# Layer norm sums through TensorE's four column groups in two steps, and the first four weight units of each phase by token thirds

## The chip, the cores and the metric

The kernel runs on 1 core of one Trainium2 chip. The metric is the device time of one execution in microseconds, lower is better. The engines are TensorE (PE), VectorE (DVE), ScalarE (ACT), GpSimd (POOL) and SyncE (SP, which issues the loads). Each runs its own program in order and waits for the others by semaphores.

## What is computed

One step of a two-layer trunk in fp32: an S5 state-space layer and a short gated convolution, each followed by a causal ConvFFN, on 1024 prompt tokens and 8 sample tokens. Four layer norms lie between and behind these parts.

```python
def layer_norm(x, g, b):
    xf = x.astype(jnp.float32)
    mu = jnp.mean(xf, axis=-1, keepdims=True)
    var = jnp.mean(jnp.square(xf - mu), axis=-1, keepdims=True)
    return ((xf - mu) * lax.rsqrt(var + LN_EPS) * g.astype(jnp.float32) + b.astype(jnp.float32)).astype(x.dtype)

def conv_ffn(h, buf, w_up, conv_w, conv_b, w_down):
    up = h @ w_up
    conv_out, new_buf = causal_dwconv(up, buf, conv_w)
    conv_out = conv_out + conv_b
    val, gate = conv_out[..., :D_FF], conv_out[..., D_FF:]
    return (jax.nn.gelu(gate) * val) @ w_down, new_buf

def trunk(x, c, s5_re, s5_im, conv_buf, ffn_buf, p):
    ...
    for i in range(DEPTH):
        shift, scale, gate = mods[:, i, 0, 0], mods[:, i, 0, 1], mods[:, i, 0, 2]
        h = modulate(x, shift, scale)
        ...
        x = layer_norm(ALPHA * x + gate[:, None, :] * m, p['ln_g'][i, 0], p['ln_b'][i, 0])
        shift, scale, gate = mods[:, i, 1, 0], mods[:, i, 1, 1], mods[:, i, 1, 2]
        h = modulate(x, shift, scale)
        f, fb = conv_ffn(h, ffn_buf[i], p['ffn_w_up'][i], p['ffn_conv_w'][i], p['ffn_conv_b'][i], p['ffn_w_down'][i])
        new_ffn.append(fb)
        x = layer_norm(ALPHA * x + gate[:, None, :] * f, p['ln_g'][i, 1], p['ln_b'][i, 1])
```

The width is 1024, the hidden width 2816, so x is held as 8 chunks of 128 features by 1032 tokens. The norm's mean is a sum over features, that is over partitions.

## The kernel before

Everything is feature-major: a tile row is a feature, the free dimension is the 1032 tokens, cut into three **thirds** of 344 (`TH`). A product in fp32 is made of three fp32r products: weights and activations are split into a high and a low part (`WH`, `WL`; `HH`, `HL` for the normed and modulated h; `GH`, `GL` for the hidden rows), and each 128 x 128 block costs three matmuls of 344 columns.

**Weight units.** 188 units of 128 x 1024 weights are loaded by SP and split by POOL (`split_unit`, L439 and L441) into one of four slots. A unit's slot is free again when TensorE is done with the unit four before; the list `users` says which semaphore value that is. An **up unit** gives 128 output features: three thirds of 24 matmuls, each third into its own PSUM bank. A pair of down units gives 24 **down items** of six matmuls (third x output chunk).

**Phases.** Behind the S5 part and its GLU come three phases: phase 0 is the first FFN (4 up units a group, 11 groups), phase 1 the short convolution (6 up units, 4 groups), phase 2 the second FFN. Each phase begins with a layer norm: norm 0 follows the GLU, norms 1 and 2 follow the down items of the phase before, norm 3 ends the kernel. `hidden_phase` runs up units ahead of the pair of down units of the group before; the last two pairs of a phase run in `tail`, in an order written by hand, so that the norm can begin on third 0 of the tokens while TensorE still works on thirds 1 and 2. The items of `tail` are numbered 0 to 47 (a name of this text for `j + o`); item i needs the bank of an item three or four before taken by DVE (`tail_take`, L1747).

**The norm of one third** runs over four engines. TensorE sums X over its 8 chunks with a matrix of 1/1024 (`mean`; `ONES`), DVE subtracts the mean in two halves of four chunks (`center`, L1759), ACT squares the halves (L1186), TensorE sums the squares (`variance`), ACT takes the inverse root (L1196), DVE refines it (`newton`) and multiplies in halves (`scale`, L1775), ACT modulates each half and rounds it to `HH` (`modulate` L1207, `hi` L1217), DVE forms `HL` (`low`, L1795). The second `low` of third t raises `s_h`. POOL adds six of the eight chunks into `PS` for most means and two pairs of squares for some variances (`MADD`, `VADD`), so that TensorE needs 4 or 6 fp32 matmuls and not 8.

**Behind the norm.** `first_two` runs the first two units of a phase by thirds: third 0 as soon as `h` has it, with the variance of third 1 and both sums of third 2 between, then third 1, then third 2. Units 2 and 3 follow whole. ACT evicts no up bank before all of `h` is ready, since its rows share storage with the norm's scratch; in phase 1 it first stores the FFN states from `FB` and `STF` and waits for these stores before it reloads `CWF` and `STF`. POOL splits the four units of the phase as their slots come free, then waits for third 2 of `h` and runs `residual` (24 operations, L556: X becomes alpha times the normed x), then splits the fifth unit. `low`, the GLU's last rows and `residual` read and write SBUF alone.

## Time and profile before

| | |
|---|---|
| time, median of 3 runs | 2574.35 us (2573.57 to 2574.95) |
| profiled execution | 2575.94 us, its span 2573.7 us |
| mean granted TensorE clock | 0.977 |
| PE / DVE / POOL / ACT busy | 95% / 64% / 40% / 25% of the span |
| chain that ended last | PE 84%, DVE 7%, ACT 3% |
| matmuls | 15940 |

Times in the views are us from the start of the span. Busy time of PE is the union of overlapping matmuls: back to back, matmuls of 344 columns start 0.16 us apart and are shown 0.32 us long. A timeline row gives start, length, engine, line, operation, tiles and count, and in brackets the idle time before it with what ended it. Rows of several instructions are runs of the same form. PEclk is the granted clock as a share of 2.4 GHz, where 0.5 is the lower level of 1.2 GHz.

### The profile page before, as it was taken

The numbers are of one execution on the slowest core, as the hardware profiler recorded it, in microseconds if no ns is written. First come the engines' busy times: TensorE is split into PE (matmuls) and PEld (weight loads), VectorE is DVE, ScalarE is ACT, GpSimd is POOL, SyncE is SP. The second block draws the span as 40 slices with busy tenths as digits, with TensorE's granted clock in tenths as the row PEclk, the third lists the DMA queues.
The fourth block names the chain that finished last, engine by engine and source line by source line (L and its number), as shares of the span: only waits on it lengthen the run. The fifth ranks groups of instructions, "written<-read, shape, count | busy, mean of one in ns | idle before, by whom it ended". The sixth has DMA issues, their size and how long they took to land.

```text
span 2573.7 us, 39432 instructions
## 1 busy us (share of the span) xinstructions
PE 2444.9 (95%) x15940; PEld 2337.5 (91%) x15940; DVE 1641.2 (64%) x2224; ACT 643.2 (25%) x1255; POOL 1041.8 (40%) x526
## 2 busy tenths in 40 slices
PE   5897979998999999999999999998999999999996
PEld 2786879988999999999988999997999999999995
DVE  7785953366566666667775344657577666666675
ACT  2222531145222222222224101115322122212223
POOL 3323004455444444444434534343744344444430
PEclk8898989999999999999999999999999999999998
DMA  8687951110111111111111211110111111111102
GB/s 315 225 294 259 301 193 52 46 38 23 44 50 50 50 50 50 42 50 42 49 33 31 66 40 52 50 33 25 58 50 42 50 50 42 50 50 42 42 25 74
DMA packets 79070, 200.95 MB, mean 78 GB/s; under 512 B 27328, under 2 KB 35264, under 8 KB 77760
## 3 DMA queue, kind: packets, MB, share of 16 engines
q1 hardware_dynamic: 61952, 155.83, 17.8%
q10 hardware_dynamic: 16960, 42.80, 4.8%
q8 instruction: 125, 2.05, 0.3%
q14 instruction: 33, 0.27, 0.0%
HBM read 177.47 MB, written 21.14 MB: 77 GB/s over the span
## 4 chain that ended last, share of the span: by engine, by line
PE 84%; DVE 7%; ACT 3%; DMA 2%; DVEq 2%; issue 1%; ACTq 0%; POOL 0%; SPq 0%; POOLq 0%
PE bank L618 18%; PE bank L620 18%; PE bank L619 18%; PE bank L853 8%; PE bank L855 7%; PE bank L854 7%; DMA ADA<-in_wada 2%; PE bank L896 1%; PE bank L598 1%; PE bank L842 1%; PE bank L844 1%; PE bank L843 1%; ACT XRAW L1207 1%; PE bank L893 1%; DVE X L1775 1%
## 5 line engine op out<-in xcount | busy, mean ns | idle before, releaser
L618 PE MATMUL bank<-HH,WH 128*128 128x344 f32 x3024 | 974.2, 322 | 4.4 <-DVE HL L1644 3.6
L619 PE MATMUL bank<-HL,WH 128*128 128x344 f32 x3024 | 968.5, 320 | 0.0
L620 PE MATMUL bank<-HH,WL 128*128 128x344 f32 x3024 | 968.5, 320 | 0.0
L439 POOL TENSOR_TENSOR WH<-RAW,ZERO 128x1024 fp32r<-128x1024 f32 x188 | 381.5, 2029 | 1276.1 <-PE bank L620 696.1
L618 PEld LDWEIGHTS bank<-HH,WH 128*128 128x128 f32 x3024 | 570.4, 189 | 15.2 <-issue 9.0
L620 PEld LDWEIGHTS bank<-HH,WL 128*128 128x128 f32 x3024 | 570.6, 189 | 0.0
L619 PEld LDWEIGHTS bank<-HL,WH 128*128 128x128 f32 x3024 | 570.4, 189 | 0.0
L441 POOL TENSOR_TENSOR WL<-RAW,WH 128x1024 fp32r<-128x1024 f32 x188 | 532.7, 2833 | 14.7
L1723 DVE SCALAR_TENSOR_TENSOR X<-bank,MOD,X 128x344 f32<-128x344 f32 (+1 forms) x480 | 274.2, 571 | 343.2 <-PE bank L855 240.7
L853 PE MATMUL bank<-GH,WH 128*128 128x344 f32 x1248 | 407.9, 327 | 8.2 <-DVE X L1747 8.0
L855 PE MATMUL bank<-GH,WL 128*128 128x344 f32 x1248 | 400.3, 321 | 0.0
L854 PE MATMUL bank<-GL,WH 128*128 128x344 f32 x1248 | 399.9, 320 | 0.0
L853 PEld LDWEIGHTS bank<-GH,WH 128*128 128x128 f32 x1248 | 234.6, 188 | 23.4 <-DVE X L1747 7.0
L854 PEld LDWEIGHTS bank<-GL,WH 128*128 128x128 f32 x1248 | 235.4, 189 | 0.9
L1865 DVE SCALAR_TENSOR_TENSOR ROWS<-ROWS,CWF 128x1024 f32<-128x1024 f32 x88 | 190.8, 2168 | 70.4 <-ACT ROWS L1266 70.4
L855 PEld LDWEIGHTS bank<-GH,WL 128*128 128x128 f32 x1248 | 235.1, 188 | 0.0
L1273 ACT ACTIVATE ROWS<-ROWS 128x1032 f32<-128x1032 f32 x44 | 47.1, 1070 | 623.5 <-DVE ROWS L1871 623.5
L1266 ACT ACTIVATE ROWS<-bank,CWF 128x344 f32<-128x344 f32 x264 | 174.6, 661 | 0.0
L1262 ACT ACTIVATE ROWS<-bank 128x344 f32<-128x344 f32 x264 | 124.4, 471 | 165.6 <-PE bank L620 155.7
L1870 DVE SCALAR_TENSOR_TENSOR ROWS<-STF,CWF,ROWS 128x8 f32<-128x8 f32 x88 | 127.0, 1444 | 14.3 <-issue 12.7
L1866 DVE SCALAR_TENSOR_TENSOR ROWS<-STF,CWF,ROWS 128x8 f32<-128x8 f32 x88 | 134.4, 1527 | 0.0
L1854 DVE TENSOR_TENSOR GL<-ROWS,GH 128x1032 fp32r<-128x1032 f32 x52 | 91.5, 1759 | 55.5 <-ACT GH L1275 47.6
(309 smaller groups left out, 2286.4 us busy)
## 6 DMA issues: line engine op xcount, KB each, us to landing
RAW<-in_wstream SPq DMA_DIRECT2D x188, 512.0 KB, 3.3
ADA<-in_wada ACTq DMA_DIRECT2D x40, 1024.0 KB, 5.8
s_pack<-PKA SPq DMA_DIRECT2D x8, 1344.0 KB, 6.2
PKB<-s_pack SPq DMA_DIRECT2D x12, 512.0 KB, 5.5
PKB<-s_pack SPq DMA_DIRECT2D x8, 576.0 KB, 4.7
XRAW<-in_xT SPq DMA_DIRECT2D x8, 516.0 KB, 16.5
X<-in_xT SPq DMA_DIRECT2D x1, 4128.0 KB, 13.4
out_yT<-X SPq DMA_DIRECT2D x3, 1376.0 KB, 5.6
```

What stands on the lines that cost most here:

```text
L439: pool.tensor_tensor(WH[:, slot, :], RAW[:, slot % 2, :], bc(ZERO[:, :], [128, 1024]), ALU.add).then_inc(s_hi, 1)
L441: pool.tensor_tensor(WL[:, slot, :], RAW[:, slot % 2, :], WH[:, slot, :].bitcast(F32), ALU.subtract)\
L618: pe.matmul(o, wh, hh, start=k == 0, stop=False)
L619: pe.matmul(o, wh, hl, start=False, stop=False)
L620: m = pe.matmul(o, wl, hh, start=False, stop=k == KC - 1)
L853: pe.matmul(out, wh, gh, start=q == 0, stop=False)
L854: pe.matmul(out, wh, gl, start=False, stop=False)
L855: m = pe.matmul(out, wl, gh, start=False, stop=q == 1)
L1266: act.activation(Tr[:, TH * t:TH * (t + 1)], b[:, 0:TH], ACT.Identity, bias=cwr[:, bass.ds(row, 1), 3:4].rearrange("p a b -> p (a b)"), sc ...
L1723: stt(xo, b[:, 0:w], MOD[:, gsec + o, 0:1], xo, M, A).then_inc(s_dev, 1)
L1865: stt(Tr[:, 0:SEQ], Ur[:, 1:1 + SEQ], cw[1], Tr[:, 0:SEQ], M, A)
L1866: stt(Tr[:, SEQ:NT], st[1], cw[1], Tr[:, SEQ:NT], M, A)
```

## The change

1. **Sums in two steps.** `mean` and `variance` are replaced by a part and a sum each. The part multiplies the eight chunks by 32 columns of `ONES` and writes them to four 32-partition groups of one bank (two chunks a group); ACT copies the 128 x 344 partial to `PS` with a factor of 32 (`partial`); one full fp32 matmul over `PS` gives the sum. POOL's `mean_sum` and `square_sum` go.
2. **Four units by thirds.** `first_two` becomes `first_four`: units 0 to 3 run over third 0, then third 1, then third 2. Twelve thirds don't fit eight banks; the table `FB4` names the bank of each, and third 2 of unit q waits until ACT has taken `FREE4[q]` banks of the phase. The parts stand in the middle of a third (`between`). POOL's split of unit 4 to 7 waits for third 2 of units 0 to 3.
3. **Order.** In the tail, part and sum stand two down items apart, and the part of mean 1 before items 42 and 43. DVE centres third 1 between the takes of items 43 to 46, ahead of the second `low` of third 0; ACT copies the partial of mean 1 between the two halves of third 0. At norm 0 DVE takes the GLU rows of third 1 before it scales third 0. ACT modulates and rounds half by half in thirds 1 and 2, and `squares` of third 2 stands behind both halves of third 1; DVE's `low(1, 1)` stands before `newton(2)`.

The diff, cut to its core:

```diff
-        MADD = [(1, 1, 1)] + [(1, 1, 0)] * 3
-        VADD = [(1, 1, 0)] + [(1, 0, 0)] * 3
+        FB4 = [((0, 1, 0), (3, 4, 1), (2, 6, 3), (5, 7, 4))] + [((0, 2, 0), (3, 5, 2), (1, 6, 3), (4, 7, 5))] * 2
+        FREE4 = (1, 2, 4, 5)
...
-                    seq[0] = seq[1]
+                    seq[0:4] = [(s_up, 3 * up + 9 + i) for i in range(1, 5)]
...
-                mean_sum(li, 0)
-                square_sum(li, 0)
-                if li:
-                    straight(n, n + 2)
-                    mean_sum(li, 1)
...
-                straight(n + 2, n + 4)
+                straight(n, n + 4)
                 residual(li)
...
+            def mean_part(li, t):
+
                 if li == 0:
                     pe.wait_ge(s_row, 8 + 2 * t)
                 elif t < 2:
                     pe.wait_ge(s_dev, LD_[li] + 16 * t + 24 + 2)
                 else:
                     pe.wait_ge(s_xr, li + 1)
...
+                for k in (0, 2, 4, 6, 1, 3, 5, 7):
+                    g = k // 2
+                    m = pe.matmul(BK[VB[li][t]][32 * g:32 * (g + 1), 0:TH], ONES[:, 0:32], X[:, k, TH * t:TH * (t + 1)],
+                                  start=k % 2 == 0, stop=k % 2 == 1, skip_group_check=True)
+                m.then_inc(s_part, 1)
+
+            def mean_sum(li, t):
+
+                pe.wait_ge(s_pev, part_count(li, t, 0))
+                pe.matmul(BK[MB[li][t]][:, 0:TH], ONES[:, :], PS[:, 0, :], start=True, stop=True).then_inc(s_mean, 1)
+
+            def variance_part(li, t):
+
+                pe.wait_ge(s_cent, 2 * (3 * li + t) + 2)
+                for h in range(2):
+                    pe.wait_ge(s_sq, 2 * (3 * li + t) + h + 1)
+                    for k in (4 * h, 4 * h + 2, 4 * h + 1, 4 * h + 3):
...
-                mean(li, 0)
-                items(a, 24, 2, 4, 8)
+                mean_part(li, 0)
+                items(a, 24, 2, 4, 6)
+                mean_sum(li, 0)
+                items(a, 24, 2, 6, 8)
                 items(b, 32, 1, 0, 4)
-                variance(li, 0)
-                items(b, 32, 1, 4, 8)
-                items(b, 40, 2, 0, 6)
-                mean(li, 1)
-                items(b, 40, 2, 6, 8)
+                variance_part(li, 0)
+                items(b, 32, 1, 4, 6)
+                variance_sum(li, 0)
+                items(b, 32, 1, 6, 8)
+                items(b, 40, 2, 0, 2)
+                mean_part(li, 1)
+                items(b, 40, 2, 2, 4)
+                mean_sum(li, 1)
+                items(b, 40, 2, 4, 8)
...
-            def first_two(li, n0, u0):
+            def first_four(li, n0, u0):
 
                 pe.wait_ge(s_unit, n0 + 1)
                 for t in range(3):
                     pe.wait_ge(s_h, 3 * li + t + 1)
-                    if t == 2:
-                        pe.wait_ge(s_xn, 2 * (3 * li + 2))
-                    for q in range(2):
+                    for q in range(4):
                         pe.wait_ge(s_unit, n0 + q + 1)
-                        third(BK[3 * q + t][:, 0:TH], (n0 + q) % 4, t).then_inc(s_up, 1)
+                        if t == 1 and q == 2:
+                            pe.wait_ge(s_xn, 2 * (3 * li + 3))
+                        if t == 2:
+                            pe.wait_ge(s_ev, 3 * u0 + FREE4[q])
...
+                        if t == 1 and q == 0:
+                            between = lambda: variance_part(li, 2)
+                        third(BK[FB4[li][q][t]][:, 0:TH], (n0 + q) % 4, t, between).then_inc(s_up, 1)
...
+                def partial(t, var):
+                    act.wait_ge(s_part, 2 * (3 * li + t) + var + 1)
+                    b = BK[(VB, MB)[var][li][t]]
+                    act.activation(PS[:, var, :], b[:, 0:TH], ACT.Copy, scale=float(D // 32)).then_inc(s_pev, 1)
```

What it moves, on DVE in the tail before norm 1. A pair of FSA and X rows is the take of one item of third 2; L1795 before and L1807 after is `low`, L1759 before and L1771 after is `center`. Before, from the first `low` of third 0 on:

```order
985 L1795 TENSOR_TENSOR HL<-XRAW,HH 128x4x344 [waits half_h_hi_ready]
986 L1745 TENSOR_TENSOR FSA<-FSA,bank 128x8 [waits down_bank_done]
987 L1747 SCALAR_TENSOR_TENSOR X<-bank,MOD,X 128x336
988 L1745 TENSOR_TENSOR FSA<-FSA,bank 128x8 [waits down_bank_done]
989 L1747 SCALAR_TENSOR_TENSOR X<-bank,MOD,X 128x336
990 L1795 TENSOR_TENSOR HL<-XRAW,HH 128x4x344 [waits half_h_hi_ready]
991 L1759 TENSOR_TENSOR X<-X,bank 128x4x344 [waits mean_done]
992 L1759 TENSOR_TENSOR X<-X,bank 128x4x344
```

The same place after:

```order
984 L1807 TENSOR_TENSOR HL<-XRAW,HH 128x4x344 [waits half_h_hi_ready]
985 L1771 TENSOR_TENSOR X<-X,bank 128x4x344 [waits mean_done]
986 L1757 TENSOR_TENSOR FSA<-FSA,bank 128x8 [waits down_bank_done]
987 L1759 SCALAR_TENSOR_TENSOR X<-bank,MOD,X 128x336
988 L1771 TENSOR_TENSOR X<-X,bank 128x4x344 [waits mean_done]
989 L1757 TENSOR_TENSOR FSA<-FSA,bank 128x8 [waits down_bank_done]
990 L1759 SCALAR_TENSOR_TENSOR X<-bank,MOD,X 128x336
991 L1757 TENSOR_TENSOR FSA<-FSA,bank 128x8 [waits down_bank_done]
992 L1759 SCALAR_TENSOR_TENSOR X<-bank,MOD,X 128x336
993 L1807 TENSOR_TENSOR HL<-XRAW,HH 128x4x344 [waits half_h_hi_ready]
```

Both halves of `center` and one more take moved ahead of the second `low`, whose end lets TensorE begin the phase.

On PE, at the first third of phase 1. HH, HL, WH and WL rows are the up unit; ROWS with ONES is the variance of third 1, X with ONES the mean of third 2. Before, behind the whole third:

```order
6891 L844 MATMUL bank<-HH,WL 128x344
6892 L893 MATMUL bank<-ROWS,ONES 128x344 [waits half_squares_ready]
6893 L893 MATMUL bank<-ROWS,ONES 128x344 x3
6894 L896 MATMUL bank<-ROWS,ONES 128x344 [waits half_squares_ready]
6895 L896 MATMUL bank<-ROWS,ONES 128x344 x3
6896 L882 MATMUL bank<-X,ONES 128x344 [waits residual_ready]
6897 L882 MATMUL bank<-X,ONES 128x344 x7
6898 L842 MATMUL bank<-HH,WH 128x344 [waits unit_split]
```

After, in the middle of the third (above) and at its end (below):

```order
6878 L811 MATMUL bank<-HH,WL 128x344
6879 L862 MATMUL bank<-ROWS,ONES 32x344 [waits half_squares_ready,half_centered]
6880 L862 MATMUL bank<-ROWS,ONES 32x344 x3
6881 L862 MATMUL bank<-ROWS,ONES 32x344 [waits half_squares_ready]
6882 L862 MATMUL bank<-ROWS,ONES 32x344 x3
6883 L809 MATMUL bank<-HH,WH 128x344
```

```order
6894 L811 MATMUL bank<-HH,WL 128x344
6895 L869 MATMUL bank<-PS,ONES 128x344 [waits partial_sums_in_sbuf]
6896 L846 MATMUL bank<-X,ONES 32x344 [waits residual_ready]
6897 L846 MATMUL bank<-X,ONES 32x344 x7
6898 L809 MATMUL bank<-HH,WH 128x344 [waits unit_split]
```

The variance moved half a third forward, its sum stands behind the third, and the mean's sum (not shown) stands in the middle of the next one.

## Rows read from the trace of the kernel before

**Rows 1.** Part 1 of the page: engine, busy us, share, instructions

```profile
PE 2444.9 (95%) x15940; PEld 2337.5 (91%) x15940; DVE 1641.2 (64%) x2224; ACT 643.2 (25%) x1255; POOL 1041.8 (40%) x526
```

**Rows 2.** Waits of PE: line, what for, total us, times, longest

```profile
PE bank L842 <- DVE HL L1795: 16.6, 6, 5.4
```

**Rows 3.** PE timeline at the variance of third 0, norm 0: start, length

```profile
535.94 0.32 PE L844 MATMUL bank<-HH,WL 128*128 128x344 f32 x1
536.10 2.48 PE L896 MATMUL bank<-LN,ONES 128*128 128x344 f32 x8
538.41 1.32 PE L900 MATMUL bank<-LN,ONES 128*128 128x344 f32 x4
...
539.72 0.32 PE L843 MATMUL bank<-HL,WH 128*128 128x344 f32 x1
```

**Rows 4.** PE timeline at a product over four column groups of 256 columns

```profile
161.06 0.31 PE L620 MATMUL bank<-HH,WL 128*128 128x344 f32 x1
161.30 1.07 PE L598 MATMUL bank<-ADA,SCP 128*32 128x256 f32 x16
...
162.56 0.32 PE L619 MATMUL bank<-HL,WH 128*128 128x344 f32 x1
```

**Rows 5.** PE timeline at a product that fills one column group after another

```profile
156.56 0.67 PE L666 MATMUL bank<-PKA,BD 128*32 128x128 f32 x16 [0.40 <-ACT PKA L1080]
```

**Rows 6.** PE timeline around norm 1, first row norm 0; idle time in brackets

```profile
573.56 1.42 PE L882 MATMUL bank<-X,ONES 128*128 128x344 f32 x4 [2.27 <-DVE X L1695]
...
1325.65 1.32 PE L873 MATMUL bank<-PS,ONES 128*128 128x344 f32 x4
...
1344.07 0.40 PE L853 MATMUL bank<-GH,WH 128*128 128x344 f32 x1 [0.88 <-DVE X L1747]
...
1354.57 0.32 PE L842 MATMUL bank<-HH,WH 128*128 128x344 f32 x1
...
1381.29 0.65 PE L842 MATMUL bank<-HH,WH 128*128 128x344 f32 x1 [4.12 <-DVE HL L1795]
...
1391.97 0.42 PE L842 MATMUL bank<-HH,WH 128*128 128x344 f32 x1 [1.34 <-DVE HL L1795]
...
1399.91 0.39 PE L618 MATMUL bank<-HH,WH 128*128 128x344 f32 x1
```

**Rows 7.** DVE timeline at the end of the tail before phase 1

```profile
1349.19 1.58 DVE L1795 TENSOR_TENSOR HL<-XRAW,HH 128x1376 fp32r<-128x1376 f32 x1
...
1350.77 0.56 DVE L1747 SCALAR_TENSOR_TENSOR X<-bank,MOD,X 128x336 f32<-128x336 f32 x1
...
1351.79 1.58 DVE L1795 TENSOR_TENSOR HL<-XRAW,HH 128x1376 fp32r<-128x1376 f32 x1
1353.29 3.08 DVE L1759 TENSOR_TENSOR X<-X,bank 128x1376 f32<-128x1376 f32 x2
```

**Rows 8.** DVE timeline, a low half at norm 0 during a POOL split

```profile
547.71 3.00 DVE L1795 TENSOR_TENSOR HL<-XRAW,HH 128x1376 fp32r<-128x1376 f32 x1 [0.30 <-ACT HH L1217]
```

**Rows 9.** ACT timeline at the begin of phase 1

```profile
1391.94 0.37 ACTq L1312 DMA_DIRECT2D out_fb<-FB  x1
...
1399.31 2.21 ACT L1301 ACTIVATE ROWS<-bank 128x344 f32<-128x344 f32 x6 [9.09 <-DMA out_fs<-STF]
```

**Rows 10.** POOL timelines behind norm 0 (three rows) and norm 1 (last row)

```profile
604.63 20.81 POOL L556 TENSOR_SCALAR X<-X,LC 128x344 f32<-128x344 f32 x24 [31.39 <-DVE HL L1795]
625.41 1.89 POOL L439 TENSOR_TENSOR WH<-RAW,ZERO 128x1024 fp32r<-128x1024 f32 x1
627.38 3.26 POOL L441 TENSOR_TENSOR WL<-RAW,WH 128x1024 fp32r<-128x1024 f32 x1
...
1392.02 18.39 POOL L556 TENSOR_SCALAR X<-X,LC 128x344 f32<-128x344 f32 x24 [28.56 <-DVE HL L1795]
```

**Rows 11.** Windows: start:end, length, busy of five engines, PEclk, DMA share, GB/s

```profile
1379.00:1385.00 6.00, 3.71 (x14) 3.71 (x15) 5.64 (x7) 2.47 (x5) 0.00 (x0) 0.72 0.00 0
593.00:600.00 7.00, 6.08 (x22) 6.09 (x23) 4.76 (x7) 4.58 (x8) 0.00 (x0) 0.53 0.00 1
```

More of the change, by code:

```diff
@@ L834, in _, with third @@
                 up_unit(N_GLU + i, i % 4, UP_GLU + i)
-            def third(o, slot, t):
+            def third(o, slot, t, between=None):
                 for k in range(KC):
+                    if between and k == KC // 2:
+                        between()
                     wh = WH[:, slot, 128 * k:128 * (k + 1)]
@@ L864, in down_pair, with part_count @@
                     down_item(BK[6 + i % 2][:, 0:TH], slot, g0, i // KC, i % KC)
[L866 to L874 removed]
+            def part_count(li, t, var):
+                return 2 * (3 * li + t) + var + 1
+            def mean_part(li, t):
                 if li == 0:
@@ L905, in last_glu, with variance_sum @@
+            def variance_sum(li, t):
+                pe.wait_ge(s_pev, part_count(li, t, 1))
+                pe.matmul(BK[VB[li][t]][:, 0:TH], ONES[:, :], PS[:, 1, :], start=True, stop=True).then_inc(s_var, 1)
+            def last_glu(t, lo, hi, between=None):
                 ev = 3 * (UP_GLU + 12)
@@ L1823, in layer_norm @@
                     center(0)
+                    last_glu(1)
                     newton(0)
@@ L1837, in layer_norm @@
                     low(1, 0)
+                    low(1, 1)
                 newton(2)
-                if not last:
-                    low(1, 1)
                 scale(2, 0)
```

204 lines of the change are left out of this document (92 added, 112 removed).

## The prediction, made before the changed kernel was timed

> **What bounds the kernel now.** I read the page's busy shares first: TensorE is busy for 95% of the span and no other engine for more than 64% [rows 1]. So time is saved only by taking work off TensorE or by ending its waits. The list of waits came next. The largest one after the start-up is on L842, the up-projection by token thirds that begins each phase: 16.6 us in six waits, for the low halves of `h` from DVE [rows 2]. They lie at the three layer norms in front of a phase (phases 0, 1, 2; the fourth norm ends the kernel). Then I read the timelines of PE, DVE, ACT and POOL around the second norm [rows 6, 7, 9]; the third repeats it 396 us later almost row by row.
>
> Write **h0** for the moment at which third 0 of `h` is ready (the end of its second `low`), **S** for the moment at which third 2 is, and **unit 4** for the start of the fifth weight unit of the phase. In phase 1 h0 = 1351.79 + 1.58 = 1353.4, S = 1391.9 and unit 4 = 1399.9 + 2 units x 11.34 = 1422.6 (an up unit is 72 matmuls of 0.1575 us, third = 3.78, half third = 1.89, a down item of six = 0.95; the step is in rows 3) [rows 3, 6, 7]. In phases 0 and 2 unit 4 also comes 30.5 us after S.
>
> **The sums themselves.** An fp32 matmul of 344 columns is two instructions. Twelve of them take the time from 536.10 to 539.72 - 0.16, that is 3.46 us or 0.288 each [rows 3]. Before there are 292 of them: (8+8+8)+(12+12+16) at norm 0 and (8+8+16)+(12+16+16) at the other three, 84.1 us. After, each of the 24 sums is a part of 16 instructions over four column groups and one full matmul. The nearest row for a part is L598, the same shape at 256 columns: from its predecessor's next slot at 161.06 + 0.16 = 161.22 to 162.56 - 0.16 = 162.40, 1.18 us with entry and exit [rows 4]. A quarter of the full price at 256 columns is 16 x 0.288 x 256/344 / 4 = 0.86, so 0.32 is overhead; at 344 columns the part is 1.15 + 0.32 = **1.48 us**. The full sum is 2 x 0.288, taken as 0.60. Total 24 x 2.08 = 50 us: **34 us less TensorE work**. POOL loses nine sums and five square sums, which nobody waits for there. This would be the gain if TensorE never waited for the norm.
>
> Row 5 bears on the variance parts, whose groups come as 0,1,0,1 and then 2,3,2,3: L666 sends four instructions in a row to each group and still passes 16 (128 columns each) in 0.67 us, where one behind the other would be 16 x 0.288 x 128/344 = 1.7 [rows 5]. So I price them as the mean parts. The Trainium skill ("TensorE: Matmul & The Clock Gate", Part 3) says that matmuls keep strict program order in start and end; by it a variance part would need three rounds, not two, and cost some 0.6 us more, about 1.2 us later at each S. The row speaks against it, and the sum does not use it.
>
> **Where the gain goes: h0 comes later in phases 1 and 2.** In the tail the chain runs through DVE, and the new form has more steps.
> 1. Mean 0: before 8 x 0.288 = 2.3 us. Now part 1.48, two down items 1.89, sum 0.60: 4.0, so +1.7. ACT's copy of the partial (six such PSUM copies take 2.21 us) hides under the items [rows 9].
> 2. DVE takes items 28 to 31 only after centring; PE therefore waits 2 us at item 32, and variance 0 (now 1.48 + 1.89 + 0.60 against 3.46) ends 2.1 later. The wait that ended at 1344.07 [rows 6] ends at 1346.2.
> 3. The part of mean 1 now stands before items 42 and 43 and needs item 39 taken (1349.3), so it ends at 1350.9 and item 43 at 1352.8; DVE reaches the first `low` at 1353.5 and not at 1349.19 [rows 7]: +4.3.
> 4. Behind it before: two takes and the second `low`, 4.2 us. Now half a centring, a take, half a centring, two takes, `low`: 1.58 + 1.54 + 0.55 + 1.54 + 1.10 + 1.58 = 7.9 [rows 7], +3.7.
> 5. That second `low` now starts at 1359.8. POOL starts splitting units 2 and 3 when the last item is done (1357.2), so the two collide. A `low` under a split took 3.00 us and not 1.58 [rows 8]: +1.8, between 0 and 2.4.
> Sum: h0 = **1363.2, +9.8** (bounds +7 to +11). PE runs out of items at 1357.2 and waits 6 us, where it had no wait.
>
> **From h0 to S** before: 38.5 us, with waits inside. After: four thirds of third 0 (15.1), part, sum, part, sum (4.2), one third with part and sum of variance 2 (5.9), signal 0.2, then from variance 2 to S 14.7 as before less the `low` of 1.5 that stood inside: 13.2. In all **38.6**: the four units fill PE, but variance 2 stands behind them, so S gains nothing. After waits of 4.12 and 5.40 us the granted clock fell to its lower level, 1.2 GHz: 0.72 over 6 us and 0.53 over 7 us, that is 3.4 and 6.6 us at half rate, 1.7 and about 3 us lost [rows 11]. After the 6 us wait for h0 I take 2.5. So S = 1363.2 + 38.6 + 2.5 = **1404.3, +12.4** in phases 1 and 2.
>
> **From S to unit 4.** PE has four thirds left (15.1 us) instead of 30.5. What is late next is not PE:
> - Phases 0 and 2: POOL's `residual`, which also waits for S, takes 20.8 us and the split of unit 4 another 5.2 [rows 10]. It was hidden, since 26.1 < 30.5. Now unit 4 = **S + 26.1** and PE waits some 10 us, then loses 2.5 to the clock: S + 28.6. The most that the earlier work can give here is 30.5 - 28.6 = 1.9.
> - Phase 1: the third-2 matmul of unit 0 needs a bank, hence ACT's first eviction, and ACT first stores the FFN state and waits for it: 1391.94 to 1399.31 [rows 9]. So S + 7.9 + 15.1 + 2 (clock) = S + 25.0; POOL (18.4 + 5.2) is ready before [rows 10].
>
> **Sum.** Phase 2: +12.4 + 28.6 - 30.5 = +10.5. Phase 1: +12.4 + 25.0 - 30.7 = +6.7. Phase 0 has no down items: its mean 2 waited for DVE's last GLU rows until 573.56 [rows 6], which two-input POOL work had stretched; with POOL's sums gone and the splits earlier I put it at 569.7. From there 1.5 + 4.4 + 7.6 + 5.9 + 0.2 + 13.2 = 32.8 to S = 602.5 to 604, against 604.6 [rows 10]: -1.4, and with 28.6 for 30.5, -3.3. Last norm: more hops (part, copy, sum) against less work: variance 1 ends 0.9 later, variance 2 0.5 to 1, +0.9. Total +14.8 on the profiled execution's 2575.94 us (span 2573.7 and 2.2 around it), which is 1.6 over the median of 2574.35: **2589 us**, own range 2580 to 2598.
>
> **Rivals.**
> - **The cover works, POOL caps it.** If h0 does not move (the steps above overlap better), phases 0 and 2 gain 3 and 2, phase 1 gains 5.7, the last norm loses 0.9: -10, 2565 us. It decides at h0 + 5: with x for the delay of h0 the sum is 2x - 10. For it: waits of 16.6 us are there to be covered. Against it: step 4 is plain program order on DVE.
> - **Late, but without collision and clock.** h0 +8.0, no time at half rate: phase 1 +0.3, phase 2 +3.6, phase 0 -5.8, end +0.5: -1.4, 2573 us, no change. Against it: every wait over 3.1 us on PE around a norm was followed by the lower clock.
> - **All of it arrives.** 34 us of work and some 25 of waits off: 2520 us. It needs POOL and ACT to be ready, which rows 9 and 10 speak against.
> - **Parts dear.** If the parts overlap by two and not four, each costs 2.6, not 1.48: four to six of them lie before each S, so +5 per norm more at four norms: 2609. The Trainium skill ("TensorEngine Tiling (Array Packing)", Overview, Key Properties) says that a change of tiling mode drains the engine, for 48 changes here. The 0.32 us found in row 4 already holds one entry and one exit; by a full drain beyond that the time would go the way of this rival.
>
> **Chances.** Forecast 0.60; dear parts 0.10; no change 0.13; POOL caps 0.12; all arrives 0.05. The range 2565 to 2601 leaves out the last and the dear parts, 0.15. Faster by over 0.2% (5.1 us, about what a measurement here can tell): 0.17; within: 0.13; slower: 0.70.
>
> **What would show it.** In the changed profile: the block L846 of 16 instructions in about 1.5 us; a PE wait of some 6 us for DVE's `low` before the first third in phases 1 and 2; one of about 8 us for ACT before the third-2 matmuls in phase 1; one of about 10 us for POOL's split before unit 4 in phases 0 and 2; PEclk under 1 after each. I am wrong if h0 stays within 5 us of its place after the tail's first mean, or if unit 4 follows S by much less than 26 us.

## The result, and the profile after

The changed kernel takes **2599.88 us** (median of 4 runs, 2597.81 to 2603.22) against 2574.53 for the kernel before (4 runs): ratio 1.0100, 95% interval 1.0083 to 1.0118, slower by 25 us. Its profiled execution took 2597.81 us with a span of 2596.0; that of before 2575.94 and 2573.7.

The page's first part (engine, busy us, share, instructions) answers to [rows 1]:

```profile
PE 2425.3 (93%) x16080; PEld 2313.7 (89%) x16080; DVE 1655.8 (64%) x2224; ACT 649.4 (25%) x1277; POOL 1003.7 (39%) x503
```

TensorE is busy for 19.6 us less and the span is 22.3 us longer, so about 42 us of new waits stand in it. The list of PE's waits (line, what for, total us, times, longest) shows where; it answers to [rows 2], without the rows of the stages ahead of norm 0 and the small ones:

```profile
PE bank L583 <- POOL WL L441: 20.7, 2, 10.4
PE bank L820 <- DVE X L1759: 18.5, 8, 2.8
...
PE bank L809 <- issue: 11.9, 2, 5.9
...
PE bank L809 <- ACT ROWS L1313: 8.0, 1, 8.0
PE bank L862 <- DVE X L1771: 6.2, 1, 6.2
PE bank L809 <- DVE X L1787: 5.8, 3, 1.9
...
PE bank L583 <- ACT ROWS L1313: 4.8, 1, 4.8
```

L809 to L811 are the thirds (L842 to L844 before), L583 to L585 the up units from unit 4 on, L820 to L822 the down items. The 16.6 us of waits for `low` of [rows 2] have become 5.8 + 11.9: the two waits "issue" of 5.9 us are the waits for the second `low` of third 0 in phases 1 and 2 (the profile names no releaser, but the matmul starts 0.11 us after that `low` ends). Beside them stand 20.7 us for POOL, 8.0 and 4.8 for ACT, and the waits for takes grew from 8.0 to 18.5.

PE's timeline of the changed kernel, from norm 1 to unit 5 of phase 1, with unit 4 of phases 0 and 2 as the first and the last row (start, length; in brackets the idle time before and what ended it). It answers to [rows 6]:

```profile
629.03 0.66 PE L583 MATMUL bank<-HH,WH 128*128 128x344 f32 x1 [10.40 <-POOL WL L441]
...
1322.47 1.36 PE L846 MATMUL bank<-X,ONES 128*32 128x344 f32 x16
...
1330.33 0.40 PE L820 MATMUL bank<-GH,WH 128*128 128x344 f32 x1 [1.93 <-DVE X L1759]
...
1342.96 0.40 PE L820 MATMUL bank<-GH,WH 128*128 128x344 f32 x1 [2.77 <-DVE X L1759]
...
1360.35 0.62 PE L809 MATMUL bank<-HH,WH 128*128 128x344 f32 x1 [5.95 <-issue]
...
1393.29 0.40 PE L809 MATMUL bank<-HH,WH 128*128 128x344 f32 x1 [1.92 <-DVE X L1787]
...
1409.04 0.62 PE L809 MATMUL bank<-HH,WH 128*128 128x344 f32 x1 [7.97 <-ACT ROWS L1313]
...
1425.63 0.32 PE L583 MATMUL bank<-HH,WH 128*128 128x344 f32 x1
...
1441.97 0.66 PE L583 MATMUL bank<-HH,WH 128*128 128x344 f32 x1 [4.84 <-ACT ROWS L1313]
...
1838.19 0.66 PE L583 MATMUL bank<-HH,WH 128*128 128x344 f32 x1 [10.25 <-POOL WL L441]
```

To compare stages, cut every trace at the first instruction of mean 0 at each norm (526.2, 1325.65, 1721.7 and 2508.6 before; 523.9, 1322.47, 1731.80 and 2531.2 after). A stage then runs from one norm's mean 0 to the next one's and holds the phase between. All kernels of the study, in us:

| kernel | phase 0 | phase 1 | phase 2 | last norm to end | median of runs |
|---|---|---|---|---|---|
| before | 799.4 | 396.1 | 786.9 | 65.1 | 2574.53 |
| changed | 798.6 | 409.3 | 799.5 | 64.8 | 2599.88 |
| low_first | 796.8 | 405.2 | 795.8 | 65.0 | 2588.50 |
| splits_first | 799.3 | 404.8 | 801.6 | 66.3 | 2595.90 |
| stores_async | 796.8 | 403.6 | 797.7 | 64.8 | 2589.78 |
| all_three | 798.0 | 391.8 | 796.8 | 64.5 | 2577.63 |
| hold_splits | 798.0 | 404.8 | 797.8 | 64.8 | 2589.73 |
| slot_counts | 796.4 | 404.9 | 799.6 | 64.8 | 2593.32 |
| sums_only | 799.5 | 408.6 | 798.3 | 64.9 | 2597.51 |
| one_step | 806.2 | 419.3 | 808.1 | 70.9 | 2632.01 |
| slot_early | 792.9 | 390.1 | 789.6 | 66.4 | 2564.13 |
| takes_early | 793.2 | 387.2 | 786.7 | 60.5 | 2554.92 |
| interleaved | 788.1 | 387.6 | 783.6 | 60.1 | 2545.31 |

One trace's stage is good to about 2 us: phase 0 is the same code in the changed kernel, low_first, stores_async and hold_splits, and reads 796.8 to 798.6; mean 0 of norm 0 starts anywhere from 522.1 to 526.8 though nothing ahead of it was edited. The loss is in phase 1 (+13.2) and phase 2 (+12.6); phase 0 (-0.8) and the end (-0.3) are even. Part of that scatter is the granted clock behind TensorE's short waits. The code up to S of phase 0 is the same in the changed kernel, takes_early and all_three; before the part of mean 2 there TensorE waits 3.02, 3.03 and 3.01 us, and behind it the granted clock over 7 or 8 us was 0.54, 0.52 and 1.00 and S came 78.2, 78.4 and 75.5 us after mean 0.

### The profile page after: what moved, and what is told of

It is laid out like the page before. It is cut to its first block, busy times and chain, and to the rows that moved or that the text cites. A ratio compares the mean times of both kernels' runs of the same rounds, so it can differ in the third digit from the quotient of the medians.

```text
span 2596.0 us, 39713 instructions
## 1 busy us (share of the span) xinstructions
PE 2425.3 (93%) x16080; PEld 2313.7 (89%) x16080; DVE 1655.8 (64%) x2224; ACT 649.4 (25%) x1277; POOL 1003.7 (39%) x503
## 3 DMA queue, kind: packets, MB, share of 16 engines
q1 hardware_dynamic: 61952, 155.83, 17.5%
## 4 chain that ended last, share of the span: by engine, by line
PE 82%; DVE 7%; POOL 3%; DMA 2%; DVEq 2%; ACT 2%; issue 1%; ACTq 0%; SPq 0%; POOLq 0%
PE bank L583 17%; PE bank L585 17%; PE bank L584 17%; PE bank L820 8%; PE bank L822 7%; PE bank L821 7%; DMA ADA<-in_wada 2%; POOL X L535 2%; PE bank L809 1%; PE bank L811 1%; PE bank L810 1%; PE bank L563 1%; DVE TQ L1617 1%; PE bank L862 1%; PE bank L846 1%
## 5 line engine op out<-in xcount | busy, mean ns | idle before, releaser
L583 PE MATMUL bank<-HH,WH 128*128 128x344 f32 x2880 | 930.9, 323 | 29.8 <-POOL WL L441 20.7
L584 PE MATMUL bank<-HL,WH 128*128 128x344 f32 x2880 | 924.8, 321 | 0.0
L585 PE MATMUL bank<-HH,WL 128*128 128x344 f32 x2880 | 924.5, 321 | 0.0
L439 POOL TENSOR_TENSOR WH<-RAW,ZERO 128x1024 fp32r<-128x1024 f32 x188 | 389.7, 2073 | 1374.2 <-PE bank L585 691.3
L583 PEld LDWEIGHTS bank<-HH,WH 128*128 128x128 f32 x2880 | 545.3, 189 | 41.1 <-POOL WL L441 21.2
L585 PEld LDWEIGHTS bank<-HH,WL 128*128 128x128 f32 x2880 | 545.6, 189 | 0.0
L584 PEld LDWEIGHTS bank<-HL,WH 128*128 128x128 f32 x2880 | 545.4, 189 | 0.0
L441 POOL TENSOR_TENSOR WL<-RAW,WH 128x1024 fp32r<-128x1024 f32 x188 | 529.5, 2816 | 14.8
L820 PE MATMUL bank<-GH,WH 128*128 128x344 f32 x1248 | 411.4, 330 | 18.5 <-DVE X L1759 18.5
L822 PE MATMUL bank<-GH,WL 128*128 128x344 f32 x1248 | 403.4, 323 | 0.0
L820 PEld LDWEIGHTS bank<-GH,WH 128*128 128x128 f32 x1248 | 236.8, 190 | 37.6 <-issue 20.7
L822 PEld LDWEIGHTS bank<-GH,WL 128*128 128x128 f32 x1248 | 237.4, 190 | 0.0
L809 PE MATMUL bank<-HH,WH 128*128 128x344 f32 x384 | 130.6, 340 | 26.8 <-issue 11.9
## 6 DMA issues: line engine op xcount, KB each, us to landing
XRAW<-in_xT SPq DMA_DIRECT2D x8, 516.0 KB, 16.6
```

The lines of the kernel that those rows point to most:

```text
L439: pool.tensor_tensor(WH[:, slot, :], RAW[:, slot % 2, :], bc(ZERO[:, :], [128, 1024]), ALU.add).then_inc(s_hi, 1)
L441: pool.tensor_tensor(WL[:, slot, :], RAW[:, slot % 2, :], WH[:, slot, :].bitcast(F32), ALU.subtract)\
L583: pe.matmul(o, wh, hh, start=k == 0, stop=False)
L584: pe.matmul(o, wh, hl, start=False, stop=False)
L585: m = pe.matmul(o, wl, hh, start=False, stop=k == KC - 1)
L809: pe.matmul(o, wh, hh, start=k == 0, stop=False)
```

## The experiments

Each starts from the changed kernel or from another one here, and all compute everything. Every kernel was timed beside the kernel before on its chip; those medians were 2574.14 (low_first, splits_first, stores_async, all_three), 2575.39 (sums_only, one_step, slot_early, takes_early) and 2575.11 (hold_splits, slot_counts, interleaved). Gains against the changed kernel are differences of medians from different chips, and the ratios put them up to 2 us lower or higher.

### Three suspected causes, each alone, then together

low_first, DVE's order in the tails before phases 1 and 2 (the order as it results; the last norm keeps its own):

```
                     low(0, 0)
-                    center(1, (0,))
-                    take(40, 2, 4, 5)
-                    center(1, (1,))
-                    take(40, 2, 5, 7)
-                    low(0, 1)
-                    take(40, 2, 7, 8)
+                    take(40, 2, 4, 6)
+                    low(0, 1)
+                    center(1)
+                    take(40, 2, 6, 8)
```

> The changed kernel with one edit: in the tails before phases 1 and 2 DVE runs two takes, the second low half of third 0, then both halves of centring 1, then the last two takes (the order of the kernel before). Theory (h0 is late by DVE's program order): in phase 1 the second low half starts at about 1353.5 instead of 1356.76 and h0 comes at 1355 to 1357 instead of 1360.24; TensorE's wait of 5.95 us for it shrinks under 2.5 us and no half clock follows (2.4 us). Variance 1 then waits for the squares, which end near 1361.3, so its part starts 2.8 us earlier than at 1364.05, and S moves by about 3 to 5 us in each of the two phases: -6 to -10 us, 2590 to 2594. Rival (h0 is hidden behind the chain of variance 2 anyway): within 2 us of the changed kernel, 2598 to 2602.

Measured: **2588.50**, ratio 1.0057 (1.0040 to 1.0074), 11 us less than the changed kernel. DVE's timeline, two rows of the changed kernel and then two of low_first:

```profile
1350.62 1.58 DVE L1807 TENSOR_TENSOR HL<-XRAW,HH 128x1376 fp32r<-128x1376 f32 x1
...
1356.76 3.48 DVE L1807 TENSOR_TENSOR HL<-XRAW,HH 128x1376 fp32r<-128x1376 f32 x1
```

```profile
1351.23 1.58 DVE L1807 TENSOR_TENSOR HL<-XRAW,HH 128x1376 fp32r<-128x1376 f32 x1
...
1353.82 1.58 DVE L1807 TENSOR_TENSOR HL<-XRAW,HH 128x1376 fp32r<-128x1376 f32 x1
```

The second `low` starts 30.7 us after mean 0 and not 34.3, and it is 1.58 instead of 3.48 us long since it is nearly done when POOL's split begins (1355.08). TensorE's wait for h0 fell from 5.95 to 0.50 us, with 0.83 us for centring 1 behind it, and S came 74.0 us after mean 0 in place of 78.6. Phases 1 and 2 gained 4.1 and 3.7, inside the 6 to 10 us forecast; the median gained 1.5 us more than the forecast's bound. The theory holds; the rival (h0 hidden) is out.

splits_first, POOL:

```
             def layer_norm(li, n):
-                straight(n, n + 4)
+                straight(n, n + 4 + 3)
                 residual(li)
```

(with the later calls of `straight` shortened to match)

> The changed kernel with one edit: on POOL the splits of units 4, 5 and 6 of each phase stand ahead of the residual. Theory A (POOL alone delays unit 4 in phases 0 and 2): the 10.4 us and 10.25 us waits for the split end when ACT has evicted unit 2, at 620.5 instead of 629.03, and the half clock behind them goes: 8.5 + 2.4 us in each of two phases, -22 us, 2578. Theory B (the splits then collide with DVE's first convolutions, whose eight instructions and product take 9.1 us from 608.54 to 617.62 beside the residual and took 19.0 us beside splits from 621.44 to 640.54): ACT's eviction of unit 2 waits for that product and comes 8 to 10 us later, unit 4 starts at 626 to 630 and the gain is 0 to 3 us per phase: 2594 to 2601. I hold B the likelier.

Measured: **2595.90**, ratio 1.0084 (1.0067 to 1.0101), 4 us less: theory B. In phase 2 unit 4 started 23.1 us after S and not 26.9, now for ACT; behind it a wait for the residual appeared at the third down item. PE's rows, and ACT's copy of the first product in the same place:

```profile
1829.76 0.62 PE L583 MATMUL bank<-HH,WH 128*128 128x344 f32 x1 [6.40 <-ACT ROWS L1276]
...
1882.83 0.65 PE L820 MATMUL bank<-GH,WH 128*128 128x344 f32 x1 [3.55 <-DVE X L1735]
```

```profile
1827.68 1.06 ACT L1285 ACTIVATE GH<-ROWS 128x1032 fp32r<-128x1032 f32 x1 [8.38 <-DVE ROWS L1891]
```

ACT waited 8.38 us there for DVE's product; in phase 0 of the changed kernel it was 3.08. So POOL is not alone: take its split away and DVE's product, run beside the split, is the next one, 4 us earlier. In phase 1 the edit gained 4.5 us; unit 5 waited 1.3 us for ACT there and not 4.8. The residual's later end also held DVE, which waits for it ahead of its third unit pair.

stores_async, ACT at the begin of phase 1:

```
             act.dma_start(fs1[0], STF[:, :, 1, :]).then_inc(s_fout, 16)
-            act.wait_ge(s_fout, 32)
-            act.dma_start(CWF[:, :, :, :], cwf[1]).then_inc(s_late, 16)
-            act.dma_start(STF[:, :, :, :], stf[1]).then_inc(s_late, 16)
             short_conv(UP_SC, C_SC)
...
+                    if c == 0:
+                        act.wait_ge(s_fout, 32)
+                        act.dma_start(CWF[:, :, :, :], cwf[1]).then_inc(s_late, 16)
+                        act.dma_start(STF[:, :, :, :], stf[1]).then_inc(s_late, 16)
                     act.wait_ge(s_prod, c0 + c + 1)
```

> The changed kernel with one edit: in phase 1 ACT issues the two state stores but waits for them, and issues the reloads, only after it has evicted the first three units. Theory: evictions start at about 1402.2 instead of 1408.44, the wait of 7.97 us before the third-2 matmuls becomes about 1.2 as in phases 0 and 2, without its half clock (1.7 us). POOL's split of unit 4 is then last: residual until 1416 to 1419, split until 1421 to 1424, so unit 4 starts 2 to 4 us earlier than 1425.63; DVE's first product starts near 1412 instead of 1418.79, so the wait of 4.84 us at unit 5 and its half clock (2.3 us) go: -5 to -11 us, 2589 to 2595. Rival: POOL stretched by DVE to S + 27 takes the whole of it back: within 2 us of 2600.

Measured: **2589.78**, ratio 1.0063 (1.0046 to 1.0079), 10 us less, of which 5.7 in phase 1. PE's waits of stores_async from 1395 to 1480:

```profile
PE bank L583 <- POOL WL L441: 7.4, 1, 7.4
PE bank L809 <- ACT ROWS L1313: 0.2, 1, 0.2
```

The 7.97 us are gone, but POOL's split takes nearly all of it back at unit 4 (7.4 us; unit 4 at 1424.77, 102.9 after mean 0, against 103.2). What was won is the wait at unit 5, which is gone, since the product began earlier. My split of the gain over the two places was wrong, the size right.

all_three is the sum of the edits.

> The changed kernel with the three edits of low_first, splits_first and stores_async. If the three causes are separate and add: -8 - 2 - 8 = -18 us, about 2582. If POOL and ACT were each other's cover in phase 1 (each edit alone is taken back by the other), the three together give more than their sum there: another 3 to 6 us, 2576 to 2579. If the loss is in the two-step sums themselves, none of it helps: over 2595.

Measured: **2577.63** (10 runs), ratio 1.0013 (1.0003 to 1.0023), 22 us less. The three gains alone sum to 25.5, so over the whole kernel they nearly add, but not by stage. In phase 1 they are worth 17.5 together and 4.1 + 4.5 + 5.7 = 14.3 alone: POOL and ACT covered one another there. The place of unit 4 shows it beyond one trace's scatter. It starts 24.6 us after S in the changed kernel, 25.9 in splits_first (where TensorE waits 6.4 us for ACT), 24.6 in stores_async (7.4 for POOL), 24.9 in low_first, and 17.0 in all_three. PE's waits of all_three from 1388 to 1430:

```profile
PE bank L809 <- ACT ROWS L1313: 1.8, 1, 1.8
PE bank L583 <- ACT ROWS L1313: 1.4, 1, 1.4
```

Phase 2 got back 2.7 only, for splits_first costs 2.1 in it. Phase 1 is now 4.3 us shorter than before.

### The wait that was not foreseen

The 4.84 us at unit 5 of phase 1. DVE's first product in the changed kernel, beside POOL's five splits in a row from 1418.35 to 1444.85:

```profile
1418.79 2.54 DVE L1928 TENSOR_TENSOR ROWS<-ROWS 128x1032 f32<-128x1032 f32 x1 [17.73 <-ACT ROWS L1313]
1421.40 2.20 DVE L1931 COPY CB<-ROWS 128x10 f32<-128x10 f32 x1
...
1429.24 1.85 DVE L1935 SCALAR_TENSOR_TENSOR ROWS<-STC,CWC,ROWS 128x8 f32<-128x8 f32 x1
...
1436.55 3.23 DVE L1941 TENSOR_TENSOR ROWS<-ROWS 128x1032 f32<-128x1032 f32 x1
```

It takes 21.0 us with no idle time inside. Before, the same work ran from 1401.55 to 1413.36 with 3.86 us of idle time in it:

```profile
1401.55 1.65 DVE L1915 TENSOR_TENSOR ROWS<-ROWS 128x1032 f32<-128x1032 f32 x1 [9.62 <-ACT ROWS L1301]
...
1412.00 1.35 DVE L1928 TENSOR_TENSOR ROWS<-ROWS 128x1032 f32<-128x1032 f32 x1 [3.86 <-ACT ROWS L1301]
```

ACT waits for its end before it evicts unit 3, whose banks unit 5 needs. hold_splits, POOL in phase 1:

```
-            straight(N_SC + 4, N_F1)
+            straight(N_SC + 4, N_SC + 5)
+            pool.wait_ge(s_prod, C_SC + 1)
+            straight(N_SC + 5, N_F1)
```

> The changed kernel with one edit on POOL, in phase 1 alone: after the split of unit 4 it waits for DVE's first product before it splits unit 5. It is a test of the wait of 4.84 us at unit 5 (1437.13 to 1441.97) that the prediction did not have. Theory (POOL's backlog of splits stretches DVE's first product, and ACT, which waits for that product before it evicts unit 3, holds the bank of unit 5): without splits of units 5 to 7 beside it the product ends by about 1431 to 1434 instead of 1439.8, the split of unit 5 ends by 1437 to 1439, the wait at unit 5 falls under 2 us and the half clock behind it (2.3 us) goes: -4 to -7 us, 2593 to 2596. Rival (the product is late only because it starts late, 1418.79): the product keeps its 21 us, the held splits add their own delay, 2600 to 2606.

Measured: **2589.73** (5 runs), ratio 1.0063 (1.0049 to 1.0077), 10 us less, of which 4.5 in phase 1. The same instructions in hold_splits, and POOL's next split behind them:

```profile
1419.35 2.54 DVE L1930 TENSOR_TENSOR ROWS<-ROWS 128x1032 f32<-128x1032 f32 x1 [19.08 <-ACT ROWS L1315]
1421.96 2.20 DVE L1933 COPY CB<-ROWS 128x10 f32<-128x10 f32 x1
...
1426.11 0.22 DVE L1937 SCALAR_TENSOR_TENSOR ROWS<-STC,CWC,ROWS 128x8 f32<-128x8 f32 x1
...
1427.90 1.23 DVE L1943 TENSOR_TENSOR ROWS<-ROWS 128x1032 f32<-128x1032 f32 x1
```

```profile
1429.21 1.89 POOL L439 TENSOR_TENSOR WH<-RAW,ZERO 128x1024 fp32r<-128x1024 f32 x1 [5.08 <-DVE ROWS L1943]
```

The product takes 9.8 us instead of 21.0 (its first two instructions still lie beside the split of unit 4), and no wait at unit 5 is left: it starts 37.3 us after S and not 40.9. The cause is shown. The median moved by more than the 4.5 us of the stage, and beyond the forecast; the rest lies in stages that the edit does not touch, and I count it as spread.

slot_counts, where POOL learns that a slot is free:

```
-                    seq[0:4] = [(s_up, 3 * up + 9 + i) for i in range(1, 5)]
+                    seq[0:4] = [(s_up, 3 * up + 9 + i) for i in range(4)]
```

> The changed kernel with one edit: the splits of units 4 to 7 of a phase wait for count 9 + i of the thirds from i = 0, not from i = 1 (one third less; the slot is read last by that one). In phases 0 and 2 POOL is in the residual until far later, so nothing moves; in phase 1 POOL's idle 2.57 us at 1415.78 go, and the splits behind it come 2 us earlier, under the same product of DVE: 0 to -3 us, 2597 to 2600. Rival (these counts are the fault of the changed kernel): -5 us or more, since they explain the gain of slot_early over all_three.

Measured: **2593.32** (5 runs), ratio 1.0077 (1.0063 to 1.0091), 6.6 us less, 4.4 in phase 1. This went the rival's way. The change waits for one third more than it must; POOL's 2.57 us of idle time before the split of unit 4 look harmless, since unit 4 starts when the thirds end. But the whole backlog of splits moves with it: the product ended at 1434.74, after 17.5 us, and the wait at unit 5 was 1.4 us in place of 4.8. Against S, product and unit 5 both come 2.1 us earlier. hold_splits, splits_first, stores_async and slot_counts all shorten this one wait, so their gains in it do not add.

### Which half of the change does it

sums_only keeps the two-step sums and takes back the order of units (`first_two` with the buffers of before), with DVE's order of low_first:

```
-                first_four(li, n0, u0)
-                for q in range(4, up_n):
+                first_two(li, n0, u0)
+                for q in range(2, up_n):
```

> The two-step sums without the new order of units: TensorE begins each phase with two units by thirds as in the kernel before (and the buffers and waits of before for them), DVE runs the tail in the order of low_first, ACT's copies of the partial sums stay. Theory (the chain with its extra steps sets S, and two units cannot cover it): S comes no earlier than in low_first (74.0 us after mean 0 of norm 1; before 66.3), TensorE waits 7 us or more before the thirds 1 and 2, which before took 4.12 and 1.34 us, with half clock behind them, and units 2 and 3 follow without a gap, 30.5 us from S to unit 4 as before: 2588 to 2604 us. Rival (the sums are the good part, the order of units the bad one): the 34 us of TensorE work that they take off mostly arrive, under 2565 us.

Measured: **2597.51**, ratio 1.0085 (1.0068 to 1.0102). In its list of waits the one for `low` is the largest of all:

```profile
PE bank L809 <- DVE HL L1800: 49.2, 6, 9.7
```

49.2 us against 16.6 in [rows 2]. With the chain of the two-step sums and only two units to cover it, nothing of 34 us of saved work arrives. Against low_first, the same kernel but for the units with their banks and counts, four units are worth 7 to 9 us (9.0 by the medians, 7.2 by the ratios; 2.6, 3.4 and 2.5 in the three phases), with all the waits behind them.

one_step keeps the order of units and takes each sum at once, at the place of its part:

```
-                for k in (0, 2, 4, 6, 1, 3, 5, 7):
-                    g = k // 2
-                    m = pe.matmul(BK[VB[li][t]][32 * g:32 * (g + 1), 0:TH], ONES[:, 0:32], ...,
-                                  start=k % 2 == 0, stop=k % 2 == 1, skip_group_check=True)
+                for k in range(8):
+                    m = pe.matmul(BK[MB[li][t]][:, 0:TH], ONES[:, :], ..., start=k == 0, stop=k == 7)
```

> The changed kernel with its order of units and all its waits, but each of the 24 sums taken in one step by eight full fp32 matmuls (16 instructions) at the place of the part, without ACT's copy. This prices the two-step form: 4.6 us of TensorE work in place of 1.39 + 0.58 = 1.97 as the changed kernel shows them, so +2.6 us for each sum on the path and less where TensorE waits anyway. Theory: of 24 sums some 12 to 18 lie on the path, +30 to +50 us: 2630 to 2650. Rival (the parts are as dear as full sums): no change, 2600 or less.

Measured: **2632.01** (2 runs), ratio 1.0221 (1.0200 to 1.0241), 32 us more: 1.3 us for each of 24 sums, half of the 2.6 by which they differ. The two-step form is good in itself, and half of its gain does not arrive. Its own hops and sums that stand where TensorE waits anyway can both be the reason; no run separates them.

### Repairing it

slot_early: low_first, stores_async, slot_counts, and two splits (three in phase 1) ahead of the residual.

> The changed kernel with the edits of low_first and stores_async, and POOL: the splits of units 4 and 5 ahead of the residual in phases 0 and 2, of 4 to 6 in phase 1, and each of the splits of units 4 to 7 waits for the last third that reads its slot (count 9 + i from i = 0), where the changed kernel waits for one third more. Against all_three (2577.63): the wait of 3.5 and 3.2 us for the residual before the third down item of phases 0 and 2 goes with its half clock, since the residual starts one split (5.2 us) and one third (3.8 us) earlier; the first product of DVE begins its collision earlier but ends earlier too, so unit 4 comes 0 to 3 us sooner: -8 to -14 us, 2564 to 2570. Rival (unit 6 now waits for the split behind the residual, 37 + 5 us after S against 43): nothing gained, 2574 to 2580.

Measured: **2564.13**, ratio 0.9956 (0.9940 to 0.9973): faster than before. The wait for the residual at the third down item is gone in both phases, and unit 4 of phase 2 starts 22.3 us after S (23.0 in all_three).

takes_early adds, in the tails:

```
-                    take(24, 2, 0, 4)
+                    take(24, 2, 0, 6)
                     center(0)
-                    take(24, 2, 4, 8)
-                    take(32, 1, 0, 4)
+                    take(24, 2, 6, 8)
+                    take(32, 1, 0, 6)
                     newton(0)
...
```

and ACT's `partial(1, 0)` between `modulate(0, 1)` and `hi(0, 1)`.

> slot_early and two more edits in the tails. DVE takes items 28 and 29 before it centres third 0, and items 36, 37 before the Newton steps and 38, 39 between the two halves of the scaling, in places where it waited 3.3 and 4.0 us in the changed kernel; ACT copies the partial of mean 1 between the modulation and the high part of half 1, not ahead of them. The waits of 1.93 and 2.77 us before items go in three tails, about 14 us together; a wait of 1 to 3.3 us for the take of item 39 stays before the part of mean 1. Where the end of the tail is bound by DVE's chain and not by the items, it gives back half: -3 to -10 us against slot_early. Rival (all hidden behind the chain through ACT and DVE): within 2 us of slot_early.

Measured: **2554.92**, ratio 0.9920 (0.9903 to 0.9936), 9.2 us less. The waits for takes in the tail before phase 1 are gone. In their place PE waits 1.3 us before the part of mean 1 and 2.0 for ACT's copy of its partial; the largest gain is in the last norm (66.4 to 60.5). Of these 5.9 us some 1.5 are slot_early's own bad luck: most of the others took 64.5 to 65.0 there, and in slot_early the clock had fallen behind its wait of 1.93 us at 2504.95.

interleaved adds POOL's residual in two pieces in phases 0 and 2, and DVE's wait for it only where it is needed:

```
+                    straight(n, n + 5)
+                    residual(li, (0,))
+                    straight(n + 5, n + 7)
+                    residual(li, (1, 2))
```

> takes_early with two more edits. In phases 0 and 2 POOL splits unit 4, then runs the residual of third 0 (8 of 24 instructions), splits units 5 and 6, and runs the other 16; and DVE waits for the residual only ahead of its first take of a down item, not ahead of the product of unit pair 2. Theory (what is left at unit 4 of phases 0 and 2 is DVE's first product stretched by the splits of units 4 and 5, 5.78 us of wait twice with half clock behind it): beside the one-input residual the product takes about 10 us, unit 2 is evicted 3 to 5 us earlier and the waits fall to 1 to 3 us: -6 to -14 us, 2541 to 2549. Rival (POOL's total of four splits and a residual is what counts, and the late split of unit 7 takes the gain): within 3 us of 2555.

Measured: **2545.31**, ratio 0.9895 (0.9880 to 0.9910): 29 to 30 us faster than before by the medians (27 by the ratio), 54.6 faster than the changed kernel. Its PE row at unit 4 of phase 0 and the ACT row behind which the wait ended (in phase 2 it was 2.70 us):

```profile
617.02 0.40 PE L590 MATMUL bank<-HH,WH 128*128 128x344 f32 x1 [2.77 <-ACT ROWS L1288]
```

```profile
614.94 1.06 ACT L1297 ACTIVATE GH<-ROWS 128x1032 fp32r<-128x1032 f32 x1 [3.81 <-DVE ROWS L1907]
```

5.8 us became 2.8, and ACT waited 3.81 us for the product, close to the 3.08 beside the residual alone.

## Why the prediction was right, and where it was off

The time lies in the range (2565 to 2601), at its upper end, and on the forecast side, but outside the forecast's own range (2580 to 2598): 25 us were lost and some 15 forecast. The mechanism was the forecast one; to compare its absolute times, add 3.2 us to the changed kernel's (its mean 0 of norm 1 started at 1322.47, not 1325.65).

**The sums.** A part was put at 1.48 us and a sum at 0.60. PE's timeline at the variance of third 0, norm 0, answers to [rows 3]:

```profile
535.34 1.38 PE L862 MATMUL bank<-LN,ONES 128*32 128x344 f32 x16
536.64 0.43 PE L809 MATMUL bank<-HH,WH 128*128 128x344 f32 x1
```

The matmul ahead of the part starts at 535.09, its next slot is 535.25, and the next third starts at 536.64: 1.39 us. Rival **parts dear** (2.6) is out as the price of every part. This is a variance part with its groups as 0,1,0,1, 2,3,2,3, and it is as short as the mean part, whose order is 0,1,2,3, 0,1,2,3 (1.36 shown, at 1322.47). The third round, 0.6 us more by the working on record, is not there. The Trainium skill ("TensorE: Matmul & The Clock Gate", Part 3) has matmuls start and end in strict program order; this trace differs where matmuls go to different column groups. The 16 instructions start in four rounds of four (at 535.34, 535.65, 535.94 and 536.23). Those of the first half of the squares fill groups 0 and 1 alone, so every round holds two of the second half, and instructions of the second half start before earlier ones of the first.

The price of 1.4 us needs both halves of the squares, which the prediction did not say. The variance part of third 1, norm 0, took 2.50 us at the full clock, with its instructions starting two at a time, for the second squares ended only at 559.53. The last norm has one of 2.73 us (at 2563.04), low_first also one at each of norms 1 and 2. That is the price of the rival, for some of the parts:

```profile
558.44 2.50 PE L862 MATMUL bank<-LN,ONES 128*32 128x344 f32 x16
```

```profile
558.40:561.00 2.60, 2.60 (x18) 0.97 (x18) 2.60 (x2) 1.15 (x2) 2.60 (x2) 1.00 0.00 0
```

The drain at a change of tiling mode ("TensorEngine Tiling (Array Packing)" of the Trainium skill, Key Properties) can be, in the part of 1.39 us, no more than the 1.39 - 1.15 = 0.24 us by which a part exceeds a quarter of the full price.

**h0.** Steps 1 to 5 hold to some 0.3 us. The wait for item 40 ended at 1342.96 + 3.2 = 1346.2 (1346.2 forecast); h0 came at 1360.24 + 3.2 = 1363.4 (1363.2); PE waited 5.95 us (6). The collision of the second `low` with the split was put at +1.8 and was 3.48 - 1.58 = 1.9.

**h0 to S.** 1401.03 - 1360.24 = 40.8, against 38.6 + 2.5 = 41.1. S moved by +12.3 relative to mean 0 (forecast +12.4).

**S to unit 4.** Phases 0 and 2: 629.03 - 602.10 = 26.9 and 1838.19 - 1811.27 = 26.9 (26.1 forecast), with waits of 10.40 and 10.25. Phase 1: 1425.63 - 1401.03 = 24.6 (25.0), with the wait for ACT of 7.97 (8). POOL's residual is the reason in phases 0 and 2, as [rows 10] had it:

```profile
602.21 21.63 POOL L535 TENSOR_SCALAR X<-X,LC 128x344 f32<-128x344 f32 x24 [37.15 <-DVE HL L1807]
623.80 1.89 POOL L439 TENSOR_TENSOR WH<-RAW,ZERO 128x1024 fp32r<-128x1024 f32 x1
625.77 3.21 POOL L441 TENSOR_TENSOR WL<-RAW,WH 128x1024 fp32r<-128x1024 f32 x1
```

**Where it was off.** The forecast was +14.8 on the profiled execution; the stages measured -0.8 + 13.2 + 12.6 - 0.3 = +24.7.
- Phase 1: +6.7 forecast, +13.2 measured, the largest miss. The term "S to unit 4" was right, but I stopped at unit 4. DVE's first product, and the eviction of unit 3 behind it, decide unit 5. The row for it was in the trace of before (the product at 1401.55), and the change moves it from beside the residual to beside five splits. It cost 4.84 us and some 2.2 at half clock (13.2 less the 6.2 by which unit 4 had moved, less 4.8). hold_splits shows it. Behind it stands a smaller miss: I did not see that the new counts hold each slot for one third too long. slot_counts shows 4.4 us of it, in the same wait and not on top.
- Phase 0: -3.3 forecast, -0.8 measured. The part of mean 2 did come earlier (at 42.8 us after mean 0; 43.5 forecast), but after a wait of 3.02 us, and I charged no lower clock for that one: 0.54 in the row for 566 to 573 below. S was then 78.2 after mean 0, as before (78.3). In all_three and interleaved, where the clock stayed full behind the same wait, S came at 75.5.
- Phase 2: +10.5 forecast, +12.6 measured: S +13.2 for +12.4, and 0.8 at unit 4. The first can be the clock's luck: the same code gave 77.8 us from mean 0 to S in stores_async and 79.5 in the changed kernel, where the clock granted over the 7 us behind the wait of 1.93 us was 1.00 and 0.76. Last norm: +0.9 forecast, -0.3 measured.

**The rivals.** "The cover works" failed at its point of decision: h0 moved by 10.0 us relative to mean 0 in phase 1 and by 11.4 in phase 2, not by less than 5. "No collision and clock" failed on both. "All of it arrives" is refuted by the result, and sums_only shows that the sums alone do not bring it either. What I wrote of the units themselves, that they fill PE but give S nothing, understates them: low_first against sums_only gives them 7 to 9 us.

Open is how the rest of low_first's, stores_async's and hold_splits's gains over the changed kernel spreads: their stages account for 7.8, 5.7 and 4.5 of 11.4, 10.1 and 10.2 us, and the others differ by less than one trace can tell. The clock behind the short waits, which differed between traces of the same code, can carry some us of it; that it carries all is not shown.

## What to carry to other kernels

Saving work on the busiest engine pays only while its waits do not grow. A split of a sum into part, copy and sum puts two more hops into the chain that the engine waits for, so look first at what stands between them on the engine that carries the chain: here a centring and one take, moved ahead of one instruction, made up 11 of the 25 us lost. When a change lets an engine start earlier on work with buffers, follow each resource (weights, banks, the eviction and what *it* waits for) past the first place at which the engine stops, for at least as many units as there are buffers; and try the causes together as well as alone, since two of them can hide each other: here no edit moved unit 4 of phase 1 forward against S alone, and the three together did by 7.6 us.
